# Moving the opening of the delta rule's next step beside the present one

**Profile.** How to read it: one execution, slowest core, us unless ns; L and a number is a source line. 1 busy time by engine, 2 the same in 40 slices (tenths; PEclk the granted TensorE clock), 3 DMA queues, 4 the chain that set the end, 5 groups by cost and what they waited for, 6 DMA issues and landing times.

```text
span 1939.9 us, 22527 instructions
## 1 busy us (share of the span) xinstructions
PE 1643.7 (85%) x9465; PEld 1134.9 (59%) x9465; DVE 877.7 (45%) x1306; ACT 559.2 (29%) x955; POOL 168.4 (9%) x156
## 2 busy tenths in 40 slices
PE   4979888999999978878876777758689999999984
PEld 3756565887888746556655556546455555455541
DVE  5652745554355347585767556652521111111112
ACT  2212634442244233474444213221211111111110
POOL 0005000110011003000004112200000000000000
PEclk8988998999999989999987788879799999999997
DMA  9363011314422508101200000004149999999995
GB/s 375 147 259 134 1 44 44 108 30 133 131 65 60 180 10 163 44 1 45 87 0 1 1 2 2 2 1 191 76 196 407 419 419 414 417 393 421 418 410 203
DMA packets 120730, 312.99 MB, mean 161 GB/s; under 512 B 25777, under 2 KB 73905, under 8 KB 92849
## 3 DMA queue, kind: packets, MB, share of 16 engines
q1 hardware_dynamic: 102000, 235.33, 32.9%
q10 hardware_dynamic: 14016, 71.96, 9.1%
q0 software_dynamic: 4608, 4.21, 0.6%
HBM read 305.17 MB, written 18.87 MB: 167 GB/s over the span
## 4 chain that ended last, share of the span: by engine, by line
PE 61%; DVE 17%; DMA 10%; ACT 7%; issue 4%; ACTq 1%; SPq 1%; POOL 0%; DVEq 0%; POOLq 0%
PE bank L2204 10%; PE bank L146 9%; PE bank L147 9%; PE bank L148 9%; DMA weight_ring<-w_up_dram 7%; PE bank L2153 4%; PE bank L2222 4%; DVE dn_conv L1462 2%; PE bank L425 1%; PE bank L1611 1%; DVE w_lo L350 1%; DVE dn_c L1748 1%; PE bank L796 1%; ACT w_hi L343 1%; PE bank L767 1%
## 5 line engine op out<-in xcount | busy, mean ns | idle before, releaser
L2204 PE MATMUL bank<-weight_ring,residual_T 128*64 128x512 f32 x768 | 232.5, 611 | 21.8 <-DMA weight_ring<-w_up_dram 13.1
L2204 PEld LDWEIGHTS bank<-weight_ring,residual_T 128*64 128x64 f32 x768 | 76.6, 141 | 151.4 <-issue 148.7
L2440 DVE TENSOR_TENSOR hidden<-hidden,bank 128x256 f32<-128x256 f32 x32 | 13.5, 421 | 301.4 <-ACT hidden L2503 301.4
L146 PE MATMUL bank<-mlp_hT_hi,w_mlp_hi 128*128 128x512 f32 x352 | 138.4, 393 | 9.6 <-DVE mlp_hT_lo L456 9.6
L350 DVE TENSOR_TENSOR w_mlp_lo<-weight_ring,w_mlp_hi 128x1024 fp32r<-128x1024 f32 (+1 forms) x60 | 79.8, 1332 | 133.5 <-ACT w_mlp_hi L343 133.5
L147 PE MATMUL bank<-mlp_hT_lo,w_mlp_hi 128*128 128x512 f32 x352 | 137.7, 391 | 0.0
L148 PE MATMUL bank<-mlp_hT_hi,w_mlp_lo 128*128 128x512 f32 x352 | 137.5, 391 | 0.0
L146 PE MATMUL bank<-hT_hi,w_hi 128*128 128x512 f32 (+2 forms) x272 | 117.2, 431 | 22.4 <-DVE w_lo L350 9.5
L350 DVE TENSOR_TENSOR w_lo<-weight_ring,w_hi 128x1024 fp32r<-128x1024 f32 x60 | 76.7, 1288 | 108.4 <-ACT w_hi L343 108.4
L2222 PE MATMUL bank<-expert_down,hidden 128*64 128x512 f32 x512 | 115.9, 592 | 0.6 <-ACT hidden L2507 0.6
L2204 PE MATMUL bank<-expert_up,residual_T 128*64 128x512 f32 x256 | 113.3, 595 | 0.0
(11 more groups left out here) (415 smaller groups left out, 3265.8 us busy)
## 6 DMA issues: line engine op xcount, KB each, us to landing
expert_down<-w_down_dram ACTq DMA_DIRECT2D x64, 1024.0 KB, 12.9
weight_ring<-w_gate_dram SPq DMA_DIRECT2D x48, 1024.0 KB, 9.0
weight_ring<-w_up_dram SPq DMA_DIRECT2D x48, 1024.0 KB, 17.8
weight_ring<-mod_w_dram SPq DMA_DIRECT2D x12, 2048.0 KB, 10.7
weight_ring<-w_in_dram SPq DMA_DIRECT2D x11, 2048.0 KB, 8.9
weight_ring<-ffn_up_dram SPq DMA_DIRECT2D x20, 1024.0 KB, 7.6
expert_up<-w_gate_dram SPq DMA_DIRECT2D x16, 1024.0 KB, 17.6
expert_up<-w_up_dram SPq DMA_DIRECT2D x16, 1024.0 KB, 21.5
```

The source lines that it names most:

```text
L146: t.do.matmul(out, lhs[0], rhs[0], start=first, stop=False)
L2204: last = t.do.matmul(bank[half * CAP:(half + 1) * CAP, :], src[:, k, at:at + CAP], sides[half][:, k], start=k == 0, stop=k == DC - 1)
```

**Starting point.**

| what | value |
|---|---|
| time, median of 3 runs | 1937.57 us (1934.93 to 1939.27) |
| the profiled execution: its own time, its span | 1941.82 us, 1939.9 us |
| TensorE busy | 1643.7 us (85%) |
| VectorE busy | 877.7 us (45%) |
| ScalarE busy | 559.2 us (29%) |
| GpSimd busy | 168.4 us (9%) |
| mean granted TensorE clock | 0.922 |

**Task.**

```python
diff = gc[..., :, None] - gc[..., None, :]
decay = jnp.where(incl, jnp.exp(jnp.where(incl, diff, 0.0)), 0.0)
kb = k * beta[..., None]
lower = jnp.where(strict, jnp.einsum('bhnid,bhnjd->bhnij', kb, k) * decay, 0.0)
a_mat = jnp.eye(c, dtype=f32) + lower
rhs = jnp.concatenate([v * beta[..., None], kb * jnp.exp(gc)[..., None]], axis=-1)
sol = lax.linalg.triangular_solve(a_mat, rhs, left_side=True, lower=True, unit_diagonal=True)
u, w = sol[..., :dv], sol[..., dv:]
qk = jnp.einsum('bhnid,bhnjd->bhnij', q, k) * decay

def step(state, inp):
    q_c, k_c, u_c, w_c, g_c, qk_c = inp
    v_new = u_c - jnp.einsum('bhck,bhkv->bhcv', w_c, state)
    o_c = (jnp.einsum('bhck,bhkv->bhcv', q_c * jnp.exp(g_c)[..., None], state)
           + jnp.einsum('bhij,bhjv->bhiv', qk_c, v_new))
    g_last = g_c[..., -1:]
    state = (state * jnp.exp(g_last)[..., None]
             + jnp.einsum('bhck,bhcv->bhkv', k_c * jnp.exp(g_last - g_c)[..., None], v_new))
    return state, o_c
```

**Patch.** The opening leaves the units of a step and becomes generators of its own (first_tensor, first_vector, first_scalar), which run a step ahead and start some rounds late, so that their instructions stand among those of the joins and the recurrence. A round that only runs the opening comes ahead of step 0. The opening uses the fourth bank alone, for decay, qk, kk, QKT and LT in this order; the output of a step waits until the last copy from it. The tiles b, f and g (exponentials, transposed L, transposed QK) are doubled, and two temporary tiles are added. Their room is partly the second third of the weight ring, so the expert weights, loaded into it later, wait for the end of the delta rule and are loaded in the order 1, 0, 2. The semaphores of the expert overflow path, which share the budget, are merged. The core of the diff:

```diff
-UNIT_PE = marks("decay", "kk", "qk", "LT", "QKT", "sq0", "sqT0", "x0", "sq1", "sqT1", "x1", "sq2", "x2", "turn0", "w0",
-                "j0", "turn1", "w1", "j1", "U", "WT", "ws0", "o0", "kd0", "ws1", "o1", "kd1")
-UNIT_DVE = marks("bg", "decay", "QK", "strict", "L", "N", "NT", "X", "sq0", "x0", "sq1", "x1", "sq2", "x2", "j0", "j1", "WT",
+UNIT_PE = marks("sq0", "sqT0", "x0", "sq1", "sqT1", "x1", "sq2", "x2", "turn0", "w0", "j0", "turn1", "w1", "j1", "U", "WT",
+                "ws0", "o0", "kd0", "ws1", "o1", "kd1")
+UNIT_DVE = marks("sq0", "x0", "sq1", "x1", "sq2", "x2", "j0", "j1", "WT",
                  "new0", "fade0", "state0", "new1", "fade1", "state1", "o")
-UNIT_ACT = marks("eg", "decay", "LT", "QKT", "sqT0", "sqT1", "turn0", "w0", "turn1", "w1", "U")
+UNIT_ACT = marks("sqT0", "sqT1", "turn0", "w0", "turn1", "w1", "U")
 UNIT_POOL = marks("qe", "kd", "vb", "kb", "J0", "J1")
+
+FIRST_PE = (("decay",), ("qk",), ("kk",), ("QKT",), ("LT",))
+FIRST_DVE = (("bg",), ("decay",), ("QK",), ("strict", "L"), ("N", "NT", "X"))
+FIRST_ACT = (("eg", "decay"), ("QKT",), ("LT",))
...
+        spare = [m.ring[1][:, i * 512:(i + 1) * 512] for i in range(8)] + [m.place(f"dn_spare{i}", 7168 + i * 512, 512) for i in range(2)]
+        self.twice = [{c: (self.buf[dr][c], spare[5 * dr + i]) for i, c in enumerate("bfg")} for dr in range(2)]
+        self.first_tmp = [spare[5 * dr + 3:5 * dr + 5] for dr in range(2)]
...
-    def both(unit, *args):
-
-        for step in range(TT):
-            running = [unit(*args, dr, step) for dr in range(2)]
+    def both(e, unit, first=None):
+
+        for step in range(-1, TT):
+            running = [unit(e, dr, step) for dr in range(2)] if step >= 0 else []
+            if first and step + 1 < TT:
+                running += [first(e, dr, step + 1) for dr in range(2)]
             while running:
                 running = [u for u in running if next(u, "done") != "done"]
...
+    def first_tensor(self, t, dr, step):
+
+        m, bank = self.m, self.m.bank[4 * dr + 3]
+        mine = m.sem["dn_pe_first"]
+        i = self.tile(dr, step)
+        cols = slice(i * P, (i + 1) * P)
+        low, g = self.first_tmp[dr][0], self.twice[dr]["g"][step % 2]
+        V = lambda name: self.dve_first(dr, step, name)
+        A = lambda name: self.act_first(dr, step, name)
+        yield from stretches(7)
+        t.wait_ge(*V("bg"))
+        if step >= 2:
+            t.wait_ge(*self.dve(dr, step - 2, "o"))
+        t.do.matmul(bank, m.c("ones"), low, start=True, stop=True).then_inc(mine, 1)
+        yield from stretches(2)
+        for name, off in (("qk", 0), ("kk", 4)):
+            t.wait_ge(*A("eg"))
+            t.wait_ge(*V("QK" if off else "decay"))
+            for hd in range(4):
+                last = t.do.matmul(bank[:, hd * P:(hd + 1) * P], self.qkv[:, off + hd, cols], self.qkv[:, 4 + hd, cols], start=True, stop=True)
+            last.then_inc(mine, 1)
+            yield from stretches(2)
+        t.wait_ge(*V("L"))
+        self.turn(t, bank, g).then_inc(mine, 1)
+        yield from stretches(2)
+        t.wait_ge(*A("QKT"))
+        self.turn(t, bank, low).then_inc(mine, 1)
+        yield
+
     def unit_tensor(self, t, dr, step):
...
-            t.wait_ge(*V("state0", step - 1))
-        t.wait_ge(*V("bg"))
-        t.do.matmul(B[0], m.c("ones"), b["a"], start=True, stop=True).then_inc(mine, 1)
-        yield
-        yield
-        if step:
-            t.wait_ge(*V("new1", step - 1))
-        for bank, off in ((B[1], 4), (B[2], 0)):
-            for hd in range(4):
-                last = t.do.matmul(bank[:, hd * P:(hd + 1) * P], self.qkv[:, off + hd, cols], self.qkv[:, 4 + hd, cols], start=True, stop=True)
-            last.then_inc(mine, 1)
-        yield
-        yield
-        t.wait_ge(*V("L"))
-        self.turn(t, B[0], b["d"]).then_inc(mine, 1)
-        self.turn(t, B[1], b["e"]).then_inc(mine, 1)
...
-            if step and n == 0:
-                t.wait_ge(*V("o", step - 1))
+            t.wait_ge(*self.act_first(dr, min(step + 1, TT - 1), "LT"))
...
+    def first_vector(self, v, dr, step):
+        m, b, bank = self.m, self.buf[dr], self.m.bank[4 * dr + 3]
+        mine = m.sem["dn_dve_first"]
+        i = self.tile(dr, step)
+        heads = lambda ap: ap.rearrange("p (h d) -> p h d", h=4)
+        over_heads = lambda c: c.unsqueeze(1).to_broadcast([P, 4, P])
+        g_col = self.g[:, i, dr * 4:dr * 4 + 4]
+        b_col = self.beta[:, i, dr * 4:dr * 4 + 4]
+        low, decay = self.first_tmp[dr]
+        g = self.twice[dr]["g"][step % 2]
+        Q = lambda name: self.pe_first(dr, step, name)
+        A = lambda name: self.act_first(dr, step, name)
+        V = lambda name: self.dve_first(dr, step, name)
+        yield from stretches(6)
+        if step:
+            v.wait_ge(*self.dve_first(dr, step - 1, "X"))
+            v.wait_ge(*self.pe_first(dr, step - 1, "LT"))
+            v.wait_ge(*self.dve_first(dr, step - 1, "L"))
+        v.do.tensor_tensor(heads(low), over_heads(m.c(f"cum{dr}")), g_col.unsqueeze(2).to_broadcast([P, 4, P]), ALU.mult).then_inc(mine, 1)
+        yield
+        v.wait_ge(*A("eg"))
+        v.do.tensor_tensor(heads(decay), heads(bank), over_heads(m.c(f"bar{dr}")), ALU.add).then_inc(mine, 1)
+        yield from stretches(3)
+        v.wait_ge(*A("decay"))
+        v.wait_ge(*Q("qk"))
+        if step >= 2:
+            v.wait_ge(*self.pe(dr, step - 2, "o1"))
+        v.do.tensor_tensor(g, bank, decay, ALU.mult).then_inc(mine, 1)
+        yield
+        yield
+        v.wait_ge(*V("QK"))
+        for hd in range(4):
+            c = slice(hd * P, (hd + 1) * P)
+            last = v.do.scalar_tensor_tensor(out=decay[:, c], in0=decay[:, c], scalar=b_col[:, hd:hd + 1], in1=m.c(f"strict{dr}"),
+                                             op0=ALU.mult, op1=ALU.mult)
+            if hd < 3:
+                v.step(last)
+        last.then_inc(mine, 1)
+        v.settle()
+        v.wait_ge(*V("strict"))
+        v.wait_ge(*Q("kk"))
+        v.do.tensor_tensor(low, bank, decay, ALU.mult).then_inc(mine, 1)
+        yield from stretches(4)
+        n, nT, x = (b[c] for c in "ace")
+        if step:
+            v.wait_ge(*self.dve(dr, step - 1, "new1"))
+            v.wait_ge(*self.pe(dr, step - 1, "ws1"))
+        v.wait_ge(*V("L"))
+        v.do.tensor_tensor(heads(n), heads(low), over_heads(m.c("in16")), ALU.mult).then_inc(mine, 1)
+        v.wait_ge(*A("LT"))
+        v.do.tensor_tensor(heads(nT), heads(self.twice[dr]["f"][step % 2]), over_heads(m.c("in16")), ALU.mult).then_inc(mine, 1)
+        v.wait_ge(*V("NT"))
+        v.do.tensor_tensor(heads(x), over_heads(m.c("ident")), heads(nT), ALU.subtract).then_inc(mine, 1)
+        yield
+
     def unit_vector(self, v, dr, step):
...
+    def first_scalar(self, a, dr, step):
+        bank = self.m.bank[4 * dr + 3]
+        mine = self.m.sem["dn_act_first"]
+        i = self.tile(dr, step)
+        decay = self.first_tmp[dr][1]
+        Q = lambda name: self.pe_first(dr, step, name)
+        eg, f, g = (self.twice[dr][c][step % 2] for c in "bfg")
+        yield from stretches(7)
+        a.wait_ge(*Q("decay"))
+        if step >= 2:
+            a.wait_ge(*self.dve(dr, step - 2, "state1"))
+            a.wait_ge(*self.pool(dr, step - 2, "J1"))
+        a.do.activation(eg, bank, ACT.Exp).then_inc(mine, 1)
+        a.wait_ge(*self.dve_first(dr, step, "decay"))
+        for hd in range(4):
+            c = slice(hd * P, (hd + 1) * P)
+            last = a.do.activation(decay[:, c], decay[:, c], ACT.Exp, bias=self.cum[:, dr, i, hd:hd + 1], scale=-1.0)
+            if hd < 3:
+                a.step(last)
+        a.settle()
+        last.then_inc(mine, 1)
+        yield from stretches(6)
+        a.wait_ge(*Q("QKT"))
+        a.do.activation(g, bank, ACT.Copy).then_inc(mine, 1)
+        yield
+        yield
+        a.wait_ge(*Q("LT"))
+        a.do.activation(f, bank, ACT.Copy).then_inc(mine, 1)
+        yield
+
     def unit_scalar(self, a, dr, step):
...
-        for _ in range(4):
-            yield
+        eg, fT = (self.twice[dr][c][step % 2] for c in "bf")
         if step:
             g.wait_ge(*Q("kd1", step - 1))
-        g.wait_ge(*A("eg"))
-        g.do.tensor_tensor(heads(b["h"]), self.qkv[:, 0:4, cols], heads(b["b"]), ALU.mult).then_inc(mine, 1)
+        g.wait_ge(*self.act_first(dr, step, "eg"))
...
-    def sync(self, s):
-        m, S = self.m, self.m.sem
-        for e in range(3):
+    def sync(self, s, delta):
+        m, S = self.m, self.m.sem
+        for dr in range(2):
+            s.wait_ge(*delta.dve(dr, TT - 1, "o"))
+        for e in (1, 0, 2):
             s.wait_ge(*m.used(SLAB_N - 3 + (e - SLAB_N) % 3))
             self.load_up(s, e)
```

(101 more changed lines are left out.)

2 lines of the change are left out of this document (removed).

**Forecast.** It took the delta rule to be limited by latency, not by a full engine or transfers. Saved 21 us, minus 2.5 for the first opening, plus 4 for the clock: about 22 us, so 1915 us, range 1902 to 1928.

**Outcome.** Change in run time: -0.36%.

The changed kernel takes 1934.82 us (median of 20 runs, 1925.61 to 1942.84) against 1940.38 us for the kernel before (20 runs, 1934.19 to 1951.55). The ratio is 0.9964, with a 95% interval of 0.9946 to 0.9981: faster by some 7 us, where 22 were forecast.

A forecast was written before the change was run, and what follows sets the result against it.

The forecast's parts named there:

- The gap between the steps is removed: Delta rule, between last state update and next first squaring: 17.9 us removed at each of three boundaries, 53.6 us.
- ScalarE's exponentials hold up the first join: First join: eg, a wait for VectorE's decay and four exponentials, twice, ahead of the copies, add some 5.7 us.
- 11 us added per boundary: Joins and recurrence: exponentials 5.7 us, masks and L 2, kk, qk and transposes 3.5; 7 saved per boundary, 21 in all.
- The masks: Strict masks ahead of the WT copies: 1.15 us counted for both directions, with 2 us of delay charged including L.
- N, NT and X fit into VectorE's idle time: Recurrence, behind new1: these operations fit, since VectorE is busy only 10.42 of 22 us there.
- The first opening costs 2.5 us more through one bank: Opening of the first step, chained through one bank: may cost 2.5 us more.
- 4 us back from a better clock: Squarings: TensorE should start at a better clock without the thin opening, about 1 us per step back, 4 in all.
- The way to the other side: Every insertion stalls its in-order queue fully, 18.1 us, as much as removed; kernel about 1941 us; slower given 0.03.
- The rest of the kernel only shifts: Outside the delta rule: everything else should only shift in time.

**Why the prediction was wrong.**

The time fell by some 7 us, not by 22, and the main cause is this. The change removed 53.1 us of gaps between the steps and put 50 us back into the stages beside which the opening now stands: the joins grew by 31.8 us, the part with U and WT by 4.9, the recurrences by 11.0 (about 5 of them the inserted work, the rest a lower clock of TensorE), the first opening by 2.5. Without the inserted work (only N, NT and X kept) the delta rule took 205.9 us; with it, 247.5; the kernel before took 251.0 in one trace and 247.4 in another, so of the delta rule's rearrangement 0 to 3.5 us remain. Much of the measured gain comes from elsewhere: the kernel before with nothing but the new order of the expert loads took 0.9969 of its time (0.9941 to 0.9997), about 6 us less, against 0.9964 for the whole change. The interval is wide, but between the end of the delta rule and the first expert product the one trace of each has 4.3 us for it.

Point by point:

- **The gap between the steps is removed, 17.9 us at each of three boundaries: right.** It went from 53.4 us to 0.3. The forecast called its start the last update of direction 0; it is that of direction 1. The wait of TensorE for both directions ahead of either squaring left more to be had: with a wait for the own direction alone TensorE stood idle 0.84 us there instead of 2.72, and the delta rule fell from 247.5 to 242.3 us.
- **ScalarE's exponentials hold up the first join by some 5.7 us: right.** The copies that the join waits for started 7.8 us after the first transposes (1058.2 to 1066.0) instead of 2.2, with TensorE idle for 3.96 us. What the forecast did not count is that TensorE came out of this pause at the low clock, about 2 us more in a step. With the exponentials moved among the squarings the joins fell from 19.95 to 13.3 us, but the squarings rose from 12.6 to 16.8, and the delta rule gave 6.9 us in all.
- **11 us added per boundary: too low by nearly 3.** Joins, U and WT grew by 12.2 us per boundary (10.6 and 1.6). The masks that had taken 4.06 us beside GpSimd took 1.14, as forecast. In the recurrence the inserted work cost about 1.6 us more, an estimate from the kernel with idle products in TensorE's pauses, where a recurrence at full clock took 20.7 us with an opening beside it and 19.1 without. That makes some 14 us, or 41 at three boundaries instead of 33.
- **N, NT and X fit into VectorE's idle time: nearly right.** With them alone beside it a recurrence at full clock took 18.7 us, against 18.0 to 18.1 in the kernel before.
- **The first opening costs 2.5 us more through one bank: right,** 18.30 against 15.84 us.
- **4 us back from a better clock: wrong, and this is the step that failed.** The forecast read a granted clock of 1.00 in the third recurrence and 0.72 in the opening, took the opening for the place where the clock is lost, and expected the squarings to be 1 us shorter in each step without it. The squarings took 49.5 us before and 49.1 after, at a clock of 0.83 to 0.86 before and 0.77 to 0.88 after. And the forecast had looked at one recurrence of four: the first two of the same trace ran at 0.79 and 0.76 and took 20.9 and 21.7 us instead of 18.1. In the changed kernel all four ran at 0.75 to 0.85 and took 21.8 to 22.7 us, 11.0 us more than before where the forecast had counted nothing for the clock. About 5 of the 11.0 are the inserted work (1.6 us in each of three); the other 6 are the clock, 3.8 of them in the last recurrence, which has nothing inserted beside it. With idle products in the recurrence's pauses all four ran at 1.00, and the delta rule took 237.6 us, 9.9 less. So the clock did not give 4 us back in the squarings and took some 6 more in the recurrences. The delta rule gained 3.5 us in these two traces instead of 22, and the difference is made up of the recurrences (11.0), the squarings (3.6 of the 4) and the joins with U and WT (36.7 against 33).
- **The way to the other side, that each insertion stalls its queue fully, 18.1 us per boundary:** the outcome lies nearer to it than to the forecast. The stages beside the opening grew by 15.9 us per boundary (47.7 in three), though about 2 of these are the clock of the recurrences and not a stall.
- **The rest of the kernel only shifts: wrong by about 4 us, in the kernel's favour.** One expert's weights are fetched at the delta rule's end, so six loads no longer stand close together ahead of w_down, whose issue on ScalarE's queue lies on the path to the router. The issue took 3.0 us instead of 5.7, and from the delta rule's end to the first expert product it was 128.7 us instead of 133.3. The traces with the new order do not all agree on the latter: most have 128.7 to 129.4 us, one has 131.8. The old order has one trace only.

Of the clock, the traces show this. TensorE runs at one of its two levels, 2.4 GHz (granted clock 1.00) or 1.2 (0.50), and the values between are mixtures. In the changed kernel's second recurrence its longest pauses were about 0.9 us (0.84 ahead of the second chunk of direction 0, 0.89 ahead of direction 1's), and yet the second chunk's products took 0.69 us for a piece that took 0.44 in the first: the granted clock was 1.00 up to the second chunk's first products and 0.53 from there to the end. The Trainium skill, "TensorE: Matmul & The Clock Gate", section "What's actually happening", says that the throttled state is the default and recent activity releases it; the traces agree, since with more products in the pauses all four recurrences were granted 1.00.

What stays open is why the overlapped form falls to the low clock more often. Where no opening stands between two steps (the changed kernel, the ones with another wait and with the exponentials elsewhere, and the one without later openings) 15 of 16 recurrences ran partly at 1.2 GHz; with serial openings 6 of 12 did, and two traces of the same serial delta rule differed (2 of 4 and 1 of 4). That serial openings give it a better chance is an argument from these counts, not shown. The pauses in the joins are not needed for it: the kernel without inserted work had none and still ran three recurrences at 0.72 to 0.77.

**What to carry to other kernels.**

Work moved off a chain into in-order queues is paid where it lands: cost it at the copy that its new neighbours wait for. Moving each part to the stage whose engine is idle at that time is worth trying; here one such move, the exponentials to the squarings, gave 6.9 us. Read the granted clock in every repetition of a stage before counting on it: stretches with many short pauses can come at either level (the same recurrence took 18.0 us at 1.00 in one trace and 21.7 at 0.76 in another), and a few idle products may be worth more than a rearrangement (9.9 us here against 0 to 3.5). A change that carries a side change, here an order of loads, needs that side change measured alone.

**What the runs showed of the hardware that had not been expected.**

- Products that nobody reads, two of 256 columns (0.70 us for two records) and one of 512 (1.12 us) per recurrence and direction, shortened a chain that is bound by latency: the changed kernel's recurrences went from 22.6, 22.7, 22.6 and 21.8 us to 20.7, 20.7, 20.7 and 19.1.
- The issue of four DMA loads on ScalarE's queue took 5.74 us in the kernel before and 2.8 to 3.6 us in the kernels where one of the three pairs of loads on the other queue had been issued some 50 us earlier (2.98 in the changed one). The traces do not show what held the issue.
- Four masking operations of VectorE on tiles in SBUF took 4.06 us beside GpSimd's products and 1.15 us without them, in the kernel before; beside the steps of the changed kernel they took 1.14 and 1.13 us, and the fade of a state, 0.69 us alone, took 1.19 us when GpSimd's next products began beside it. The Trainium skill, "SBUF — State Buffer", section "SBUF: two separate sides", says that an operation of VectorE with two inputs in SBUF and one of GpSimd that reads SBUF exclude each other; the masks and the fades agree.
